# A two-layer hybrid decoder step: late values in linear attention, router logits from the residual, and the first item listed on chip

## The edit

Values: the value stage at a layer's start takes the first 512 columns only (four weight units, split in high and low parts). The other 512 columns come later, in linear attention, as single float32 products of the normed activations and unsplit weights: three token tiles ahead of and in ct 0, one tile and the sample tokens in ct 1. For this the normed activations are kept in X, over the residual; layer 1's residual is stored to HBM first and both layers load the residual back (layer 0 from the input) after the late units have been consumed. The prompt values are stored after linear attention. TensorE waits for the recurrent states only just before it reads them.

Router: the logits are taken from the residual with router weights scaled by the norm's gain, chunk by chunk during the output projection; the top two are found on those, and the inverse norm scales only their difference. The normed rows are made by VectorE from the turned residual. The first item's slots are listed on chip by products of a 0/1 matrix; its rows are gathered ahead of the slot table's scatter. The idle products ahead of the first item go from 100 to 50.

```diff
-NV = 8
-U_IN = NV + NFEAT
+NV = 4
+N_SPLIT_IN = NV + NFEAT
+U_IN = N_SPLIT_IN + NV
+LATE_TILE, LATE_BANK = (0, 1, 2, TT, 3), (3, 0, 3, 7, 6)
...
+            def keep_residual(u):
+                for c in range(3) if u == 0 else (u + 2,) if u < KC - 2 else ():
+                    sp.wait_ge(out_evac, pf_ffn(0) + KC + c + 1)
+                    sp.dma_start(x_kept[:, c], X[:, c, :]).then_inc(x_spilled, 16)
...
                 for u in range(2, R):
                     slot_for(n + u)
+                sp.dma_start(X, x_kept if L else d["x"]).then_inc(x_back, 16)
                 for at, (b, part) in enumerate(piece_order):
...
-                pool.dma_start(d["ov_p"][L], V[:, 0:TT, 512:1024]).then_inc(stored_kv, 16)
...
+                pool.wait_ge(v_ready, N_VAL * (L + 1))
+                pool.dma_start(d["ov_p"][L], V[:, 0:TT, 512:1024]).then_inc(stored_kv, 16)
...
+            pool.wait_ge(xd_in, 16 * (TT + 1))
+            fetch()
+            pool.wait_ge(coded, 2)
             for tt in range(TT + 1):
                 rows = P if tt < TT else NS
                 for r in range(2):
                     n = r * (TT + 1) + tt
                     nc.gpsimd.indirect_dma_start(tab, by_rows(slot_of[0:rows, n:n + 1]), pick_u[0:rows, r, tt, :], None).then_inc(tab_in, 16)
             pool.wait_ge(tab_in, 16 * 2 * (TT + 1))
-            load_slots(lambda o, w: tab[o:o + w])
-            pool.wait_ge(rows_in, 32)
-            pool.wait_ge(xd_in, 16 * (TT + 1))
-            fetch()
...
-                pe.wait_ge(s0_in[0], 16 * (L + 1))
-                pe.wait_ge(s0_in[1], 16 * (L + 1))
+                def late_values(n, ks):
+                    if LATE_TILE[n] < TT:
+                        parts = [(ps[:, LATE_BANK[n], :], LATE_TILE[n] * P, 0)]
+                    else:
+                        parts = [(ps[NS * h:NS * h + NS, LATE_BANK[n], 0:256], SEQ, 256 * h) for h in range(2)]
+                    for k in ks:
+                        for out, t, c in parts:
+                            w = out.shape[-1]
+                            op = nc.tensor.matmul(out, X[:, k, t:t + out.shape[0]], late_w[k // 2][:, k % 2 * 512 + c:k % 2 * 512 + c + w],
+                                                  start=k == 0, stop=k == KC - 1, skip_group_check=True)
+                    if KC - 1 in ks:
+                        op.then_inc(v_half, 1)
...
                 pe.wait_ge(dve_job, (L + 1) * DVE_N[-1])
+                pe.wait_ge(act_job, L * ACT_N[-1] + ACT_N[NJ - 2])
+                late_values(0, range(KC))
                 pe.wait_ge(act_job, (L + 1) * ACT_N[-1])
-                idle_products(18, 3)
+                late_values(1, range(KC))
                 turn_kd(0)
-                idle_products(6, 3)
+                pe.wait_ge(v_ready, N_VAL * L + TT + 1 + 1)
+                late_values(2, range(KC))
...
+                        if ct == 1:
+                            late_values(3, range(KC))
+                        else:
+                            idle_products(10, 1, NS)
...
-                        idle_products(3, 3)
+                        if ct == 1:
+                            late_values(4, (j,))
+                        else:
+                            idle_products(3, 3)
...
+                def router_logits(k):
+                    for tt in range(TT):
+                        nc.tensor.matmul(ps[32 * tt:32 * tt + 32, 6, 0:P], WRG[:, k, :], X[:, k, tt * P:tt * P + P],
+                                         start=k == 0, stop=k == KC - 1)
+                    return nc.tensor.matmul(ps[0:32, 7, 0:NS], WRG[:, k, :], X[:, k, SEQ:T], start=k == 0, stop=k == KC - 1)
...
-            for k in range(KC):
-                pe.wait_ge(h_ready, 3 * KC + k - 1)
-                op = gemm(pair(0)[0:8], WRT[:, k * 8:k * 8 + 8], H[:, k, :], k, KC)
...
+            for st, w in PART:
+                for t in range(TT + 1):
+                    op = nc.tensor.matmul(ps[0:w, 7, 8 + 4 * st:11 + 4 * st], first_of[:, t, st * P:st * P + w], RW[:, 460 + 3 * t:463 + 3 * t],
+                                          start=t == 0, stop=t == TT)
...
-            idle_products(100, 1)
+            idle_products(50, 1)
...
+                if L:
+                    dve.wait_ge(x_spilled, 16 * (KC + 1))
                 for c in range(KC):
-                    v.scalar_tensor_tensor(sq[:, c % 4, :], X[:, c, :], vec(L, "g_mix")[:, c:c + 1], rinv,
+                    v.scalar_tensor_tensor(X[:, c, :], X[:, c, :], vec(L, "g_mix")[:, c:c + 1], rinv,
                                            ALU.mult, ALU.mult).then_inc(pf_ready, 1)
...
+            def normed_row(tt):
+                rows = P if tt < TT else NS
+                dve.wait_ge(xtok_ready, tt + 1)
+                v.scalar_tensor_tensor(H_tok[0:rows, tt, :], X_tok[0:rows, tt, :], rinv_rows[0:rows, tt:tt + 1], gain_row[0:rows],
+                                       ALU.mult, ALU.mult).then_inc(htok_ready, 1)
```

More of the change, by code:

```diff
@@ L388, in build @@
         ps = ctx.enter_context(nc.psum_tensor("ps", [P, 8, 512], F32))
+        ATS = [[ps[0:NS, 4 + h, 0:NS] for h in range(4)]] + [[ps[0:NS, 2 + 5 * h, 0:NS] for h in range(2)]] * 2
+        ATS_READ = [[(range(4), ps[0:NS, 4:8, 0:NS])]] + [[(range(1), ps[0:NS, 2:3, 0:NS]), (range(1, 2), ps[0:NS, 7:8, 0:NS])]] * 2
         def sq_slot(c):
@@ L469, in build @@
         for L in range(DEPTH):
-            for half in range(2):
-                released += [(unit_done, UD0[L] + 3 * half + u + 1) for u in range(3)] + [(v_half, 10 * L + 5 * half + 5)]
+            released += [(unit_done, UD0[L] + u + 1) for u in range(3)] + [(v_half, N_VAL * L + TT + 1)]
             released += [(pe_job, L * NJ + n + 1) for n in range(NJ) if HAS_W[n]]
+            released += [(v_half, N_VAL * (L + 1))] * NV
             released += [(unit_done, UD0[L] + NVU + OUT_ORDER.index(u) + 1) for u in range(U_OUT)]
@@ L582, in _ @@
                         shift((0, 13)[L] + k // 2, k % 2)
+                for u in range(NV):
+                    s = slot_for(n)
+                    sp.dma_start(ring[:, s, 0:1024], d["w_v"][L, NV + u]).then_inc(w_land[s], 16)
+                    n += 1
                 if L == 1:
@@ L940, in _, with late_values @@
                     nc.scalar.activation(LB[:, 20:24], LB[:, 24:28], ACT.Exp).then_inc(lb_exp, 1)
[L942 to L947, removed]
+                for u in range(2, NV + 1):
+                    hi(u)
+                for tt in range(TT + 1):
+                    act.wait_ge(v_half, N_VAL * L + tt + 1)
                     rows = P if tt < TT else NS
-                    if L and n == 0:
+                    if L and tt == 0:
                         act.wait_ge(stored_kv, 16 * (2 + 2 * NB))
-                    nc.scalar.activation(V[0:rows, tt, half * 512:half * 512 + 512], ps[P - rows:P, n % 8, :],
-                                         ACT.Copy).then_inc(v_ready, 1)
+                    nc.scalar.activation(V[0:rows, tt, 0:512], ps[P - rows:P, tt, :], ACT.Copy).then_inc(v_ready, 1)
+                def late_values(n, L=L):
+                    act.wait_ge(v_half, N_VAL * L + TT + 2 + n)
+                    if n == 3:
+                        for h in range(2):
+                            op = nc.scalar.activation(V[0:NS, TT, 512 + 256 * h:768 + 256 * h], ps[NS * h:NS * h + NS, LATE_BANK[n], 0:256], ACT.Copy)
+                    else:
+                        op = nc.scalar.activation(V[:, LATE_TILE[n], 512:1024], ps[:, LATE_BANK[n], :], ACT.Copy)
+                    op.then_inc(v_ready, 1)
                 for n, (kind, i) in enumerate(JOBS):
-                    if HAS_W[n] and NV + sum(HAS_W[:n]) + 1 < U_IN:
+                    if HAS_W[n] and NV + sum(HAS_W[:n]) + 1 < N_SPLIT_IN:
                         hi(NV + sum(HAS_W[:n]) + 1)
@@ L1159, in first_weights @@
                         hi(0, j)
+                if L:
+                    for c in range(KC - 2, KC):
+                        act.wait_ge(out_evac, PF0[L] + c + 1)
+                        square(2 * L + 1, sqf, c)
+                    act.wait_ge(sums_done, 2 * DEPTH + 1)
+                    nc.scalar.activation(rinv_rows[:, 0:TT], ps[:, 7, 0:TT], ACT.Ln, bias=eps_col, scale=1.0 / D_MODEL)
+                    link(nc.scalar.activation(rinv_rows[0:NS, TT:TT + 1], ps[0:NS, 7, TT:TT + 1], ACT.Ln, bias=eps_col[0:NS], scale=1.0 / D_MODEL))
+                    nc.scalar.activation(rinv_rows[:, 0:TT], rinv_rows[:, 0:TT], ACT.Exp, scale=-0.5)
+                    nc.scalar.activation(rinv_rows[0:NS, TT:TT + 1], rinv_rows[0:NS, TT:TT + 1], ACT.Exp, scale=-0.5).then_inc(rinv_ready, 1)
+                    continue
                 norm(2 * L + 1, sqf, rinv_f, lambda c: act.wait_ge(out_evac, PF0[L] + c + 1), KC - 2, first_weights)
@@ L1187, in _ @@
                 act.wait_ge(xtok_ps, tt + 1)
-                k = 2 + 2 * (tt % 3)
+                k = 2 * (tt % 3)
```

(114 more changed lines are left out.)

146 lines of the change are left out of this document (88 added, 58 removed).

## The program it belongs to

```python
for layer in range(DEPTH):            # DEPTH = 2; 512 prompt tokens and 8 x 8 sample tokens, D_MODEL = 1024
    # rmsnorm -> one input projection; its columns feed three mixers, the value columns (a_v, b_i, c_v) are 1024 wide
    proj = h @ w_in
    (a_q, a_k, a_v, a_lr, a_g, b_q, b_f, b_i, b_g, c_q, c_k, c_v) = jnp.split(proj, offsets, axis=-1)
    o_a, s_gla = gated_linear_chunked(..., heads(a_v, GLA_HEADS), ...)       # 4 heads
    o_b, s_hgrn = gated_linear_chunked(..., heads(b_i, HGRN_HEADS), ...)     # 4 heads
    o_c = dilated attention over (q, k, heads(c_v)); the prompt's c_v and the caches' new rows are outputs
    x = x + concatenate([o_a, o_b, o_c]) @ w_out[layer]
    # layer 0: x = x + swiglu(rmsnorm(x)), 2816 wide; layer 1: x = x + moe_swiglu(rmsnorm(x))

def moe_swiglu(h, w_router, w_gate, w_up, w_down):      # 8 experts, 1408 wide
    logits = (h @ w_router).astype(jnp.float32)
    top_v, top_i = lax.top_k(logits, TOP_K)             # TOP_K = 2
    gates = jax.nn.softmax(top_v, axis=-1)
    combine_w = jnp.sum(jax.nn.one_hot(top_i, N_EXPERTS) * gates[..., None], axis=-2)
    for e in range(N_EXPERTS):
        out = out + combine_w[..., e:e + 1] * swiglu(h, w_gate[e], w_up[e], w_down[e])
```

## The kernel as it stood

| what | before |
|---|---|
| median of three runs | 2054.07 us (2045.57 to 2056.16) |
| profiled execution, its span | 2053.6 us |
| TensorE busy | 1925.8 us, 94% |
| VectorE, ScalarE, GpSimd busy | 992.6, 829.8, 295.1 us |
| chain that ended last, by engine | PE 83%, DVE 6%, DMA 4%, ACT 3%, POOL 2%, issue 2% |
| DMA moved | 375.57 MB, mean 183 GB/s |

### Profiler output for the unedited kernel

How to read it: one execution, slowest core, us unless ns; L and a number is a source line. 1 busy time by engine, 2 the same in 40 slices (tenths; PEclk the granted TensorE clock), 3 DMA queues, 4 the chain that set the end, 5 groups by cost and what they waited for, 6 DMA issues and landing times.

```text
span 2053.6 us, 37811 instructions
## 1 busy us (share of the span) xinstructions
PE 1925.8 (94%) x15803; PEld 1696.1 (83%) x15803; DVE 992.6 (48%) x1403; ACT 829.8 (40%) x1193; POOL 295.1 (14%) x346
## 2 busy tenths in 40 slices
PE   6999788999999999999999788999889999999997
PEld 5999777669999999998899777669777777777875
DVE  5244564544433223325144564553356666767664
ACT  3344321563322112222344322462245565656664
POOL 2000543220100000002000443220300111011100
PEclk9999988999999999999999988999989999999998
DMA  5452200974564356522452200973447788777774
GB/s 189 162 196 72 98 1 5 406 290 156 192 241 150 96 208 245 183 74 62 155 203 98 98 1 3 377 322 106 148 163 283 266 287 277 285 268 284 282 264 118
DMA packets 79953, 375.57 MB, mean 183 GB/s; under 512 B 10161, under 2 KB 10577, under 8 KB 72497
## 3 DMA queue, kind: packets, MB, share of 16 engines
q1 hardware_dynamic: 72528, 354.47, 47.6%
q0 software_dynamic: 7296, 19.23, 3.2%
HBM read 357.21 MB, written 84.37 MB: 215 GB/s over the span
## 4 chain that ended last, share of the span: by engine, by line
PE 83%; DVE 6%; DMA 4%; ACT 3%; POOL 2%; issue 2%; POOLq 0%; SPq 0%; ACTq 0%; DVEq 0%
PE ps L1286 38%; PE ps L1764 17%; PE ps L1771 6%; PE ps L1336 4%; PE ps L1302 4%; PE ps L1280 3%; DMA scratch<-vcache 2%; PE ps L1401 2%; DVE expert_weights_lo L2323 1%; PE ps L1576 1%; ACT expert_weights_hi L1206 1%; DVE scratch L1910 1%; PE ps L1596 1%; PE ps L1435 1%; DMA normed_or_mixed<-s_hgrn 1%
## 5 line engine op out<-in xcount | busy, mean ns | idle before, releaser
L2323 DVE TENSOR_TENSOR expert_weights_lo<-weight_ring,expert_weights_hi 128x1408 fp32r<-128x1408 f32 (+1 forms) x141 | 203.3, 1475 | 100.9 <-ACT expert_weights_hi L1206 100.4
L1206 ACT ACTIVATE expert_weights_hi<-weight_ring 128x1408 fp32r<-128x1408 f32 (+1 forms) x144 | 178.1, 1262 | 98.3 <-PE ps L1764 98.3
L1286 PE MATMUL ps<-ffn_in_hi,weights_hi 128*128 128x288 f32 x704 | 209.6, 298 | 4.9 <-DVE weights_lo L2195 3.3
L1286 PE MATMUL ps<-ffn_in_lo,weights_hi 128*128 128x288 f32 x704 | 208.7, 296 | 0.0
L1286 PE MATMUL ps<-ffn_in_hi,weights_lo 128*128 128x288 f32 x704 | 207.9, 295 | 0.0
L1286 PE MATMUL ps<-proj_in_hi,proj_weights_hi 128*128 128x288 f32 x608 | 184.0, 303 | 0.0
L1764 PE MATMUL ps<-expert_weights_hi,item_in_hi 128*128 128x352 f32 x512 | 172.6, 337 | 9.3 <-DVE expert_weights_lo L2323 5.6
L1286 PE MATMUL ps<-proj_in_lo,proj_weights_hi 128*128 128x288 f32 x608 | 179.5, 295 | 0.0
L1286 PE MATMUL ps<-proj_in_hi,proj_weights_lo 128*128 128x288 f32 x608 | 178.9, 294 | 0.0
L1764 PE MATMUL ps<-expert_weights_lo,item_in_hi 128*128 128x352 f32 x512 | 166.3, 325 | 0.0
L1764 PE MATMUL ps<-expert_weights_hi,item_in_lo 128*128 128x352 f32 x512 | 166.1, 324 | 0.0
(11 more groups left out here) (352 smaller groups left out, 4373.6 us busy)
## 6 DMA issues: line engine op xcount, KB each, us to landing
weight_ring<-w_gu_moe SPq DMA_DIRECT2D x89, 704.0 KB, 6.7
ok_s<-kcache SPq DMA_DIRECT2D x16, 2032.0 KB, 10.2
ov_s<-vcache SPq DMA_DIRECT2D x16, 2032.0 KB, 9.8
weight_ring<-w_dn_moe SPq DMA_DIRECT2D x55, 512.0 KB, 5.9
residual<-w_gu_moe SPq DMA_DIRECT2D x39, 704.0 KB, 7.0
weight_ring<-w_gu SPq DMA_DIRECT2D x44, 512.0 KB, 3.7
weight_ring<-w_feat SPq DMA_DIRECT2D x38, 512.0 KB, 3.7
residual<-w_dn_moe SPq DMA_DIRECT2D x33, 512.0 KB, 4.4
```

The lines of the kernel that those rows point to most:

```text
L1206: nc.scalar.activation(EWh[:, j % NW, 0:w], slot[:, 0:w], ACT.Copy).then_inc(ew_hi, 1)
L1286: op = nc.tensor.matmul(out, x, y, start=k == 0 and n == 0, stop=k == kn - 1 and n == 2)
L2323: v.tensor_tensor(EWl[:, j % NW, 0:w], slots[q][:, 0:w], EWh[:, j % NW, 0:w], ALU.subtract).then_inc(ew_split, 1)
```

## On the chip

Faster: a run takes 3.3% less time than it did.

| | before | after |
|---|---|---|
| median | 2054.82 us (2045.57 to 2056.16) | 1982.16 us (1977.65 to 1996.91) |
| ratio after to before | | 0.9665, 95% interval 0.9623 to 0.9707 |
| profiled execution, its span | 2053.6 us | 1983.5 us |
| TensorE busy | 1925.8 us | 1878.9 us |
| DMA moved | 375.57 MB | 383.22 MB |

A forecast was written before the change was run, and what follows sets the result against it. The prediction took TensorE to bound both stretches touched, with waits on VectorE, GpSimd and DMA in the second. From 2054 us it took 48 for the values and 29 for the router: 1977 us, 1955 to 2003 in 8 cases of 10.

The forecast's parts named there:

- moving half of the values: Value stage and linear attention, both layers: 54.8 us removed, 7 us charged for DMA, net about 48 us faster.
- the router: From the last projection product to the first expert product, 58.3 us before: first expert product about 29 us earlier.
- 27.4 us per layer: Value stage at each layer's start: 120 split products of 0.228 us each leave it.
- The late products: Linear attention: about 16 us per layer, counted as even against 9.15 us of state wait and 7 us of idle products.
- The charges of DMA: Prompt values leaving in the cache stretch, the residual's spill before layer 1 normalises and its return: 7 us in all.
- Taking the logits "during the output projection": Output projection: taking logits there removes the 7.86 us of logits between it and the first expert product.
- What the prediction said would leave: Way to the first expert product: ten scatters and their landing (18 us), slot loads behind them, 7.86 us of logits.
- The other way it could end: Cache stretch 27 us longer per layer from late loads, chunk chains delayed another 15 each: about 2060 us; slower given 0.02.

## Afterwards

### Why the prediction was right, and where its terms missed

The prediction was 1977 us, 77 faster, with a range of 1955 to 2003; measured were 1982.16 us, 68.8 us faster by the ratio of the runs. It gave 48 us to moving half of the values and 29 us to the router; alone they measured 50.3 and 14.8 us. So the total came out by the values, and the range took up the router's miss.

**The main cause.** The value stage at the start of each layer was bound by TensorE, and half of its split products left it: in layer 1 the feature products began 27.1 us earlier against its start, and layer 0 was 25.5 us ahead at its last projection product. With this part alone the kernel took 2002.64 us, 50.3 us less than before. The prediction's 27.4 us per layer was right within 2.

**The late products.** The prediction put the 32 late products of a layer and the narrow sample tile at 16 us, 0.43 us a product, and set them even against 9.15 us of waiting for a state and 7 us of idle products. Both sides were too small by about two. For the price it divided 1.72 us by four entries of the trace, where two float products had left two entries each. They take 0.86 us: 20.6 us for the three tiles ahead of the first heads, and 31 us for a layer. For the room it counted what stood on the chain ahead of the first heads only. In layer 1's linear attention TensorE's idle products fell from 41.1 to 20.9 us, and its time without any work from 21.3 to 8.0 us, while the stretch went from 136.8 to 135.8 us. That these two errors cancelled was luck: the true price against the room that it had counted is a loss of 15 us a layer.

What leaves this room is the other engines' work. With seven of eight late products left out, the first group of heads took 60.4 us in layer 0 and 59.4 in layer 1, against 60.7 and 61.5 with all of them, and in layer 0 39.7 us of its chain were VectorE's, GpSimd's and ScalarE's. The late form is dearer than the split one (0.86 us against 3 x 0.228 = 0.68 us), so the gain is all in the place, none in the arithmetic. Ahead of the first heads the place is now full: with the state's wait put back ahead of the late products, 5.4 us of waiting in layer 0 made the first group of heads 8.9 us longer, in layer 1 it grew by 7.9, and the kernel took 2003.50 us, 21 us more.

**The charges of DMA.** Predicted 7 us for the residual's way out and back and the values' later store; between the profiled executions the stretches that hold them grew by 0.9 us in layer 0 (from the first window attention score to the next layer) and 2.2 us in layer 1 (from there to the first output product). The spill did not hold layer 1's start back at all: the chain has no wait for it there.

**The router is the step that failed.** The prediction took the first expert product to come 29 us earlier by this part; it came 16.7 us earlier, and the part alone measured 14.8 us (2038.40 us). Two pieces make up the difference:
- Taking the logits "during the output projection" was counted as free. TensorE is full there: the output products and the logits between them took 54.4 us instead of 51.2, 3.2 us lost.
- The stretch from the last output product to the first expert product fell from 58.3 to 38.4 us, 19.9 and not 29. What the prediction said would leave already adds up to 29 (18 us of scatters, 7.86 us of logits, and 3.1 us from there to the first fetch), so by this sum what comes in was named but not taken off. Moving the scatters behind the fetch brought 12.3 us (with them put back ahead, the stretch was 50.7 us), not the whole 18 us that they occupied before. On the chain there now stand four of the five normed rows, with 2.39 and 2.40 us for two (1.2 us each, as the prediction had them), their landing with 4.22 us, and 4.06 us for the first issue of the fetch, where the issues right behind it take 0.9 to 1.0 and the first fetch took 1.02 before. The ten sums of squares took 3.45 us here (2.24 us in four of the other kernels), where the sums before had taken 2.18.

**The other way it could end** (residual and cache pieces late by 27 us a layer) did not come: in layer 0 the residual's load was issued at 284.1 us, in the second group of heads, and took 8.2 us to land, and the window attention started at 329.2.

### What to carry to other kernels

Products can be moved off a stretch that TensorE bounds into one where it waits for other engines, even in a dearer form; look for waits and filler in its chain, and compare the room there with the whole cost of what is moved in. Before dividing a row's time by its count, check in the code how many entries one product leaves. "During a stage" is free only on an engine with slack there: on a full TensorE the small logits products cost 3.2 us here. And what a change brings in has to be taken off what it removes: here four normed rows and their landing put 9.0 us on the chain.

### What the runs showed of the hardware

A float product of 128x512 left two entries and took 0.86 us, one product of the split parts of that size 0.228 us, a ratio of 3.8. The Trainium skill's FP8 and Floating Point Precision, TensorE Precision Notes, has true FP32 take four passes through the array; the trace agrees.

A wait of TensorE cost more than its length. With the wait for the recurrent states put back ahead of the late products, TensorE waited 5.4 us in layer 0, and then the same 16 products took 16.42 us instead of 13.73 us. The granted clock was 0.50 in the 3.6 us behind the wait, which is the lower of its two levels (1.2 GHz), and 1.00 over the whole 13.7 us without the wait.

The same code took different times in linear attention, with the granted clock. The second group of heads of layer 0 took 37.4 us at 1.00 in the changed kernel and in the one with the values part alone, but 43.0 us at 0.85 with only the order of fetch and scatters changed, far behind it. With seven of eight late products left out it took 42.8 us at 0.68: fewer products, more time. And layer 1's three groups took 136.8 us in the kernel before and 130.1 us with the router part alone, whose code is the same there. So a gain or loss of some 7 us in one layer's linear attention can't be read from single executions, layer 0's gain of 3.3 us among them. The four timed runs say more: the values part alone brought 50.3 us (44.6 to 56.1), where the two value stages gave up 52.6, so all the rest of it came out near even.

An indirect DMA of GpSimd did not finish issuing while VectorE ran subtractions of two tiles in SBUF. Before, the first scatter began at 1459.69 us and ended 0.95 us after VectorE's three subtractions (1459.71 to 1464.38):

```profile
1459.71 4.67 DVE L2314 TENSOR_TENSOR expert_weights_lo<-weight_ring,expert_weights_hi 128x1408 fp32r<-128x1408 f32 x3
1459.69 5.64 POOL L832 DMA_INDIRECT slot_table<-attn_qk  x1 [75.39 <-DVE attn_qk L2299]
```

After, the fetch began while the subtractions ran, and ended 0.94 us after them:

```profile
1406.56 4.67 DVE L2439 TENSOR_TENSOR expert_weights_lo<-weight_ring,expert_weights_hi 128x1408 fp32r<-128x1408 f32 x3
1408.11 4.06 POOL L846 DMA_INDIRECT values<-normed_rows,attn_qk  x1 [77.03 <-DMA normed_rows<-values]
```
